# Value products of two attentions gathered by head, with operands split into high and low parts

**Profiler page.** One profiled execution on the slowest core, in us unless ns is written; L12 is line 12 of the kernel. 1 busy time (PEld: TensorE's weight loads), 2 busy tenths in 40 slices (PEclk: granted clock), 3 DMA queues, 4 the chain that ended last, 5 costly groups with the idle time before them and its releaser, 6 DMA issues.

```text
span 1855.5 us, 28464 instructions
## 1 busy us (share of the span) xinstructions
PE 1841.1 (99%) x11719; PEld 1504.7 (81%) x11719; DVE 1163.4 (63%) x1734; ACT 764.5 (41%) x1100; POOL 29.3 (2%) x72
## 2 busy tenths in 40 slices
PE   8999999999999999999999999999999999999999
PEld 6778778888888888777887788888887888788887
DVE  5865577777663373576788745445456787854634
ACT  5623435222222264534553344234453555334431
POOL 3000000100000000000000000000000000000000
PEclk9999999999999999999999999999999999999999
DMA  5220115333332422222222322252222222222232
GB/s 168 78 69 27 48 62 167 91 91 91 103 102 91 163 61 62 91 77 80 73 77 81 103 69 77 77 158 88 69 87 73 69 69 91 91 68 69 83 100 91
DMA packets 164889, 161.64 MB, mean 87 GB/s; under 512 B 14090, under 2 KB 146710, under 8 KB 164758
## 3 DMA queue, kind: packets, MB, share of 16 engines
q1 hardware_dynamic: 163916, 159.10, 27.7%
q10 hardware_dynamic: 842, 0.71, 0.1%
HBM read 157.69 MB, written 2.10 MB: 86 GB/s over the span
## 4 chain that ended last, share of the span: by engine, by line
PE 97%; DVE 1%; ACT 1%; issue 0%; DMA 0%; SPq 0%; DVEq 0%; ACTq 0%
PE psum L639 76%; PE psum L2150 6%; PE psum L629 2%; PE psum L2749 2%; PE psum L2726 1%; PE psum L2734 1%; PE psum L2698 1%; PE psum L574 1%; PE psum L1031 1%; PE psum L1016 1%; PE psum L1045 1%; PE psum L2842 0%; DMA x_first<-in_x_dram 0%; PE psum L583 0%; PE psum L2815 0%
## 5 line engine op out<-in xcount | busy, mean ns | idle before, releaser
L639 PE MATMUL psum<-h_hi,w_hi 128*128 128x512 f32 (+1 forms) x1440 | 571.6, 397 | 0.2
L639 PE MATMUL psum<-h_hi,w_lo 128*128 128x512 f32 (+1 forms) x1440 | 557.8, 387 | 0.0
L639 PE MATMUL psum<-h_lo,w_hi 128*128 128x512 f32 (+1 forms) x1440 | 557.4, 387 | 0.0
L426 DVE TENSOR_TENSOR w_lo<-w_raw,w_hi 128x2048 fp32r<-128x2048 f32 (+1 forms) x135 | 283.9, 2103 | 223.9 <-ACT w_hi L2947 214.3
L639 PEld LDWEIGHTS psum<-h_hi,w_hi 128*128 128x128 f32 x1440 | 270.2, 188 | 71.0 <-issue 12.2
L639 PEld LDWEIGHTS psum<-h_hi,w_lo 128*128 128x128 f32 x1440 | 270.3, 188 | 55.0
L639 PEld LDWEIGHTS psum<-h_lo,w_hi 128*128 128x128 f32 x1440 | 270.5, 188 | 51.5 <-issue 0.2
L2947 ACT ACTIVATE w_hi<-w_raw 128x2048 fp32r<-128x2048 f32 (+1 forms) x98 | 167.3, 1707 | 208.6 <-PE psum L639 203.1
L639 PE MATMUL psum<-w_hi,h_hi 128*128 128x512 f32 x352 | 139.2, 395 | 0.4 <-DVE h_lo L1863 0.4
L639 PE MATMUL psum<-w_hi,h_lo 128*128 128x512 f32 x352 | 137.1, 390 | 0.0
L639 PE MATMUL psum<-w_lo,h_hi 128*128 128x512 f32 x352 | 137.1, 389 | 0.0
(11 more groups left out here) (411 smaller groups left out, 2592.5 us busy)
## 6 DMA issues: line engine op xcount, KB each, us to landing
w_raw<-in_w_in_dram SPq DMA_DIRECT2D x162, 512.0 KB, 4.7
w_raw<-in_w_up_dram SPq DMA_DIRECT2D x40, 512.0 KB, 5.1
w_raw<-in_w_out_dram SPq DMA_DIRECT2D x24, 512.0 KB, 4.4
w_raw<-in_w_br_dram SPq DMA_DIRECT2D x48, 256.0 KB, 2.9
w_raw<-in_w_down_dram SPq DMA_DIRECT2D x22, 512.0 KB, 4.1
first_raw<-in_w_in_dram SPq DMA_DIRECT2D x8, 512.0 KB, 7.7
x_first<-in_x_dram SPq DMA_DIRECT2D x4, 512.0 KB, 5.4
up_raw<-in_w_up_dram SPq DMA_DIRECT2D x4, 512.0 KB, 7.2
```

Of the source, the lines that this page charges most:

```text
L426: eng.eng.tensor_tensor(m.wl[:, g % 2, 0:n], m.raw[:, g % 2, 0:n], m.wh[:, g % 2, 0:n].bitcast(F32), ALU.subtract).then_inc(eng.done, 1)
L639: last = pe.eng.matmul(out, a(k), b(k), start=(opens and k == 0 and i == 0), stop=(k == kt - 1 and i == 2), skip_group_check=ks is not None)
```

**Timings so far.**

| | before |
|---|---|
| time, median of 3 runs | 1856.82 us (1856.04 to 1856.89) |
| the profiled execution's own time | 1857.21 us |
| its span in the trace | 1855.5 us |
| PE busy | 1841.1 us (99%) |
| PEld busy | 1504.7 us (81%) |
| DVE busy | 1163.4 us (63%) |
| ACT busy | 764.5 us (41%) |
| chain of work that ended last | PE 97%, DVE 1%, ACT 1% |

**Task.**

```
# differential: lambda-weighted difference of two softmaxes
p = jax.nn.softmax(logits, axis=-1)
attn = (p[:, :, 0] - lam * p[:, :, 1]).astype(v.dtype)
return jnp.einsum('bhqs,bshd->bqhd', attn, v)
...
# sparse: softmax over the top-k keys of an indexer
p = jax.nn.softmax(logits, axis=-1).astype(v.dtype)
return jnp.einsum('bhqs,bqshd->bqhd', p, v_sel)
```

**Change tried.** For both attentions the value products are no longer made for each unit but once for each head, when its last unit (i = 0) is turned. ScalarE copies the turned probabilities into a high part laid out by key block, VectorE subtracts it from PSUM to get a low part; the values are split the same way (`v_hi`, `v_lo`). For each key block k, TensorE then multiplies high by high, low by high and high by low over the columns of all query blocks that see it: 512, 384, 256 and 128 columns, twelve products for a head. Bank 6 is free for the next unit's turn only when VectorE has read it. The gate's buffer `sq3` has two slots in place of four in these stages, since the room is used otherwise.

```diff
-    m.PT = take("probs_t", [P, 2, T])
+    m.pH = take("probs_t_hi", [P, 10, P], F32R)
+    m.pL = (take("probs_t_lo", [P, 7, P], F32R, over=o + 12 * KB), take("probs_t_lo2", [P, 3, P], F32R))
...
+    pt_at = (0, 4, 7, 9)
+    by_head = ("d", "s") if True else ("s",)
+    def pt_parts(i):
+        return [(k, min(2, i + 1 - k)) for k in range(0, i + 1, 2)]
...
-            turn(E, m, banks, (pf + "pt mm", u), 6, (pf + "pt", u), blocks)
+            turn(E, m, banks, (pf + "pt mm", u), 6, (pf + "pt lo" if pf in by_head else pf + "pt", u), blocks)
+
+        def head_values(u, pf):
+            h, i = units[u]
+            E.wait_ge(dve_done, E.at((pf + "pt lo", u)))
+            E.wait_ge(dve_done, E.at((pf + "v lo", h)))
+            o = start((pf + "pv", u), out_bank(u), (pf + "out", u))
+            for k in range(TT):
+                v = slice(P * h, P * h + P)
+                for n, (a, x) in enumerate(((m.vH[:, h, k, :], pt_row(k)), (m.vH[:, h, k, :], pt_row(k, True)),
+                                            (m.vL[:, k, v], pt_row(k)))):
+                    last = pe.matmul(o[:, P * k:T], a, x, start=(k == 0 and n == 0), stop=(k == TT - 1 and n == 2),
+                                     skip_group_check=True)
...
         def values(u, pf):
             h, i = units[u]
+            if pf in by_head:
+                if i == 0:
+                    head_values(u, pf)
+                return
...
         def probs_t(u, pf):
...
+                for k, n in pt_parts(i):
+                    act.activation(pt_blocks(k, n, i), PS[:, 6, P * k:P * k + P * n].rearrange("p (a b) -> p a b", a=n),
+                                   ACT.Copy).then_inc(act_done, 1)
+                    E.counted((pf + "pt hi", u, k))
+                E.alias((pf + "pt", u), (pf + "pt hi", u, k))
+                return
...
         def head_out(u, pf):
             h, i = units[u]
+            if pf in by_head and i:
+                return
...
+        def v_lo(h, pf):
+            E.wait_ge(act_done, E.at((pf + "v hi", h)))
+            dve.tensor_tensor(m.vL[:, :, c], m.V[:, :, c], m.vH[:, h, :, :].bitcast(F32), ALU.subtract).then_inc(dve_done, 1)
+        def probs_lo(u, pf):
+            E.wait_ge(act_done, E.at((pf + "pt", u)))
+            for k, n in pt_parts(i):
+                dve.tensor_tensor(pt_blocks(k, n, i, True), PS[:, 6, P * k:P * k + P * n].rearrange("p (a b) -> p a b", a=n),
+                                  pt_blocks(k, n, i).bitcast(F32), ALU.subtract).then_inc(dve_done, 1)
+        def by_head_parts(u, pf):
+            if pf in by_head:
+                probs_lo(u, pf)
+                if u % TT == 1:
+                    v_lo(u // TT, pf)
...
         for u in range(1, NU):
             p, i = mergeA + u // 2, u % 2
             if u + 1 < NU:
                 softmax_max(u + 1, "d")
+            by_head_parts(u, "d")
             if i == 0:
                 low(p + 1)
             if u + 2 < NU:
                 top(18 + u, 19 + u)
             if u + 1 < NU:
                 softmax_norm(u + 1, "d")
```

More of the change, by code:

```diff
@@ L2336, in lay_out_layers @@
     m.K = take("k_feats", [P, NH, T])
+    v = at[0]
     m.V = take("v_toks", [P, TT, BR])
+    m.vL = take("v_toks_lo", [P, TT, BR], F32R, over=v)
     m.dH = take("diff_hi", [P, NH, 2, T], F32R, over=mg)
@@ L2346, in lay_out_layers @@
     m.O = take("branch_out", [P, NH, T])
+    m.vH = take("v_toks_hi", [P, NH, TT, P], F32R, over=o)
     m.sq3 = take("squares3", [P, NH, T])
@@ L2509, in score, with pt_blocks, pt_row @@
         return m.sc[:, at:at + P * (i + 1)]
+    pt_at = (0, 4, 7, 9)
+    by_head = ("d", "s") if True else ("s",)
+    def pt_parts(i):
+        return [(k, min(2, i + 1 - k)) for k in range(0, i + 1, 2)]
+    def pt_blocks(k, n, i, lo=False):
+        a = pt_at[k] + i - k
+        if not lo:
+            t = m.pH
+        elif k >= 2:
+            t, a = m.pL[1], a - 7
+        else:
+            t = m.pL[0]
+        return t[:, a:a + (pt_at[k + 1] - pt_at[k] - 1) * (n - 1) + 1:max(1, (pt_at[k + 1] - pt_at[k] - 1) * (n - 1)), :]
+    def pt_row(k, lo=False):
+        t, a = (m.pH, pt_at[k]) if not lo else (m.pL[k // 2], pt_at[k] - 7 * (k // 2))
+        return t[:, a:a + TT - k, :].rearrange("p a b -> p (a b)")
     units = [(h, i) for h in range(NH) for i in (3, 2, 1, 0)]
@@ L2741, in turn_probs @@
             blocks = [m.Px[:, u % 2, 1 if pf == "s" else 0, P * k:P * k + P] for k in range(i + 1)]
-            turn(E, m, banks, (pf + "pt mm", u), 6, (pf + "pt", u), blocks)
+            turn(E, m, banks, (pf + "pt mm", u), 6, (pf + "pt lo" if pf in by_head else pf + "pt", u), blocks)
[10 more added lines that the diff above has]
+                                     skip_group_check=True)
+            last.then_inc(pe_done, 1)
+            E.counted((pf + "pv", u))
         def values(u, pf):
             h, i = units[u]
+            if pf in by_head:
+                if i == 0:
+                    head_values(u, pf)
+                return
             E.wait_ge(act_done, E.at((pf + "pt", u)))
@@ L3035, in exps, with v_hi @@
                     E.alias(("sread", u), ("sexp", u, 0))
+        def v_hi(pf):
+            for h in range(NH):
+                E.wait_ge(act_done, E.so_far())
+                E.wait_ge(act_done, E.at(("Levac", cv[1] if pf == "d" else bv[1], order(cv[1] if pf == "d" else bv[1])[-1])))
+                E.wait_ge(dve_done, E.at(("gla lo" if pf == "d" else "diff lo", h)))
+                act.activation(m.vH[:, h, :, :], m.V[:, :, P * h:P * h + P], ACT.Copy).then_inc(act_done, 1)
+                E.counted((pf + "v hi", h))
         def probs_t(u, pf):
-            vis = P * (units[u][1] + 1)
+            h, i = units[u]
+            vis = P * (i + 1)
             E.wait_ge(act_done, E.so_far())
             E.wait_ge(pe_done, E.at((pf + "pt mm", u)))
+            if pf in by_head:
+                if i == TT - 1 and h:
+                    E.wait_ge(pe_done, E.at((pf + "pv", u - 1)))
+                for k, n in pt_parts(i):
[4 more added lines that the diff above has]
+                return
             if u > 1:
@@ L3048, in head_out @@
             h, i = units[u]
+            if pf in by_head and i:
+                return
             E.wait_ge(act_done, E.so_far())
             E.wait_ge(pe_done, E.at((pf + "pv", u)))
+            if pf in by_head:
+                act.activation(m.O[:, h, :], PS[:, out_bank(u), :], ACT.Copy).then_inc(act_done, 1)
+                E.counted((pf + "out", u))
+                return
             act.activation(m.O[:, h, P * i:P * i + P], PS[:, out_bank(u), 0:P], ACT.Copy).then_inc(act_done, 1)
@@ L3058, in gate @@
             r = (p - base) // 2
-            if r >= 2:
+            narrow = "s" in by_head and base == mergeC or "d" in by_head and base == mergeA
+            slot, back = (i, 1) if narrow else (2 * (r % 2) + i, 2)
+            if r >= back:
                 E.wait_ge(act_done, E.so_far())
-                E.wait_ge(dve_done, E.at(("gated", base, 2 * (r - 2) + i)))
-            act.activation(m.sq3[:, 2 * (r % 2) + i, :], PS[:, bank(p, i), :], ACT.Tanh,
+                E.wait_ge(dve_done, E.at(("gated", base, 2 * (r - back) + i)))
+            act.activation(m.sq3[:, slot, :], PS[:, bank(p, i), :], ACT.Tanh,
                            scale=0.5).then_inc(act_done, 1)
@@ L3196, in scalar @@
         diff_hi(1)
+        v_hi("d")
         step(cz[1])
@@ L3236, in scalar @@
         step(bz[0])
+        v_hi("s")
         step(bz[1])
@@ L3444, in softmax_norm @@
             E.counted((pf + "normed", u))
+        def v_lo(h, pf):
+            E.wait_ge(dve_done, E.so_far())
+            E.wait_ge(act_done, E.at((pf + "v hi", h)))
+            c = slice(P * h, P * h + P)
+            dve.tensor_tensor(m.vL[:, :, c], m.V[:, :, c], m.vH[:, h, :, :].bitcast(F32), ALU.subtract).then_inc(dve_done, 1)
+            E.counted((pf + "v lo", h))
+        def probs_lo(u, pf):
+            h, i = units[u]
+            E.wait_ge(dve_done, E.so_far())
+            E.wait_ge(act_done, E.at((pf + "pt", u)))
+            if i == TT - 1 and h:
+                E.wait_ge(pe_done, E.at((pf + "pv", u - 1)))
+            for k, n in pt_parts(i):
+                dve.tensor_tensor(pt_blocks(k, n, i, True), PS[:, 6, P * k:P * k + P * n].rearrange("p (a b) -> p a b", a=n),
+                                  pt_blocks(k, n, i).bitcast(F32), ALU.subtract).then_inc(dve_done, 1)
+                E.counted((pf + "pt low", u, k))
+            E.alias((pf + "pt lo", u), (pf + "pt low", u, k))
+        def by_head_parts(u, pf):
+            if pf in by_head:
+                probs_lo(u, pf)
+                if u % TT == 1:
+                    v_lo(u // TT, pf)
         def gated(p, i):
@@ L3448, in gated @@
             r = (p - base) // 2
-            s, g = m.sq3[:, 2 * (r % 2) + i, :], m.mg[:, 2 * r + i, :]
+            narrow = "s" in by_head and base == mergeC or "d" in by_head and base == mergeA
```

(5 more changed lines are left out.)

**Outcome.** The kernel now needs 5.8% more time.

The kernel after the change takes 1963.92 us (median of four runs, 1959.05 to 1967.58) against 1856.43 us before (median of four runs beside it): a ratio of 1.0575, 95% interval 1.0562 to 1.0588, or 107.5 us more. The profiled execution's span is 1963.1 us.

The account below looks back on a forecast made before the run. The prediction took TensorE to bound the kernel before, with VectorE's new waits and work making TensorE wait: 1857 + 72 (differential attention) + 20 (sparse attention), about 1948 us, range 1890 to 1990.

Parts of the forecast that it names:

- the place of one step in VectorE's program: Low-part subtraction directly after the next unit's row maximum: VectorE stands through some 3 us until ScalarE's exponentials and copy.
- The wait a head: VectorE's waits for ScalarE's copy: estimated 9 us a head in the differential attention, 7.5 us in the sparse one.
- the differential head: Differential attention: VectorE 18.5 + 9 + 3 = 30.5 to 32 us against TensorE's 22; TensorE waits some 9, 72 over eight heads.
- The sparse attention: VectorE 11.3 + 7.5 + 3, about 22 us, near TensorE's period; uneven units cost perhaps 2.5 us a head, 20 us.
- The products: TensorE's value products: 2.24 us a head becomes about 1.7, saving 0.5 us a head, 8 us over sixteen heads.
- The strongest way to the other side: VectorE takes the waits in idle time, runs ahead during long gate panels; TensorE never starves: 1849 us; chance of faster 0.08.

**Why the prediction was right.**

The prediction was 1948 us, some 91 us above its base of 1857; measured were 1963.9 us, 107.5 us above the kernel before. Direction and mechanism held.

- **Main cause: the place of one step in VectorE's program.** The forecast said that VectorE, which subtracts the low parts directly after the next unit's row maximum, would stand until ScalarE had made the exponentials that need that maximum and then the copy. So it came: VectorE waited 129.3 us for that copy over the kernel. With the low parts moved behind the next unit's norming, and all work kept, the kernel took 1886.7 us in place of 1963.9: 77.2 of 107.5 us lie in that order. The kernel before with only such a wait put in, and no work, took 1913.8 us, 57 us more. What the wait costs beyond that comes only together with the new work and the new hand-over of bank 6, and no run takes those two apart.
- **The wait a head.** Forecast 9 us in the differential attention and 7.5 us in the sparse one; measured 10.2 us in one differential head, and 30.6 us over the first sparse attention, 7.65 us a head.
- **Mis-sized: the differential head.** The forecast took a stretch of 22 us for one head and added 9 + 3 us to the 18.5 us that VectorE was busy in it. A head is 23.3 us from maximum to maximum, with 19.7 us of VectorE. With 10.2 us of waits, 22.5 us of work (19.7 and 2.8 new) and 1.6 us of gaps, a head came to 34.0 to 34.3 us where 30.5 to 32 were forecast; the loss is 10.7 to 11.0 us a head, not 9. From the first logits to the last value products the two differential attentions lost 43.0 and 42.7 us, 85.7 us where 72 were forecast. That is most of the distance between forecast and result; 4.5 us more lie outside the four attentions, for which the sum had no term.
- **The sparse attention.** Forecast 20 us, measured 8.7 us in each of two layers, 17.4 us. That is 2.2 us a head where the forecast had 2.5; but the 2.5 had no row behind it ("perhaps"), so that it came so near is in part luck. Neither part costs much by itself there: the wait alone added 0.9 us a layer, the work with the wait moved away 1.2 us, both together 8.7 us. With the wait kept and the subtraction of the probabilities cut to two columns a block, about 6 and 5 us a layer stayed. So the wait with even little of the work costs far more than either alone; whether VectorE's lack of slack or the hand-over of bank 6 does it is not shown.
- **The products.** Forecast a gain of 0.5 us a head, measured 2.24 - 1.87 = 0.37 us, 6 us over sixteen heads. No run shows that gain in its time: no variant came below the kernel before, and in the differential attention TensorE waited for VectorE in each one that has these products.
- **Not foreseen: the end of each attention.** The last head's products need the last low parts, which VectorE makes after two rounds of the top-k and two gate steps (in the sparse attention after the gate steps alone); TensorE stood 4.21 us at the first of these ends, 11.3 us at all four, and behind the first it multiplied at the lower clock (0.63 us for a product of 512 columns, in place of 0.39). With the low parts later, making those low parts first brought the time from 1886.7 to 1875.3 us.
- **The strongest way to the other side**, VectorE taking the waits inside its idle time, failed in the differential attention: 19.7 us busy of 23.3 left 3.6 us for 10.2 us of waits.

What is left at 1875.3 us is mainly VectorE's own new work in the differential attention, 24.9 and 25.6 us a head against 23.3: with nearly all of that work left out, and the last low parts late, a head took 23.7 and 24.0 us and the time fell from 1886.7 to 1873.8 us. TensorE meets this work as a wait at its turns until VectorE has read bank 6. In the kernel at 1875.3 us:

```profile
PE psum L629 <- DVE probs_t_lo L3530: 12.7, 10, 1.8
```

With nearly all of the work left out, 4.6 us of that wait stayed. The two gains were not tried in one kernel; if they add, some 4 to 5 us stay. That wait is of this size, but no run takes the hand-over away.

The clock has a part that was not separated, and the forecast had no term for it. Over the kernel after, the mean granted clock was 0.979 where it had been 1.0, and TensorE was busy 37.1 us longer with cheaper products. This timeline of PE in the kernel after shows such a place:

```profile
929.54 0.39 PE L639 MATMUL psum<-y_hi,w_lo 128*128 128x512 f32 x1
933.51 0.69 PE L629 MATMUL psum<-ident,probs 128*128 128x128 f32 x2 [3.58 <-DVE probs L3511]
...
936.29 0.63 PE L639 MATMUL psum<-y_lo,w_hi 128*128 128x512 f32 x1
936.72 0.63 PE L639 MATMUL psum<-y_hi,w_lo 128*128 128x512 f32 x1
...
940.13 0.41 PE L639 MATMUL psum<-y_lo,w_hi 128*128 128x512 f32 x1
940.38 0.39 PE L639 MATMUL psum<-y_hi,w_lo 128*128 128x512 f32 x1
941.26 0.33 PE L629 MATMUL psum<-ident,probs 128*128 128x128 f32 x1 [0.50 <-DVE probs L3511]
```

After a wait of 3.58 us TensorE's products follow each other at 0.43 us in place of 0.23, and the granted clock from 936 to 938 is 0.50: its lower level (1.2 in place of 2.4 GHz). From 943 to 945 it is 1.00 again. A shorter wait was followed by it too: in the kernel with the low parts later, TensorE stood 1.79 us until 929.11, and its granted clock from 930 to 932 was 0.50. The Trainium skill, on the page "TensorE: Matmul & The Clock Gate", section "What's actually happening", says that the throttled state is the default and that activity releases it; the trace agrees: products run from 933.51 on, and at 940.13 they are back at full speed.

Inside the attention a part of that is hidden, since TensorE waits for VectorE anyway: after the panel that ran slowly here, TensorE still stood 0.50 us until VectorE released the next turn (941.26). At the end of the first attention it is not hidden: TensorE goes from the last products straight on to its next panel. How much of the 37.1 us is hidden in all, no run shows.

**What to carry to other kernels.**

Before a step is put into an engine's fixed program, look up what its input waits for on the other engine: a step placed right behind the step that produces X, and needing something that the other engine makes only after it has consumed X, makes the two engines wait for each other in turn instead of overlapping, as VectorE and ScalarE did here. Place such a step where the engine had to wait for that neighbour anyway; here one moved call was worth 77 us. And look separately at the last turn of a loop, where work that was harmless filler stands in front of the one thing that the next engine needs.

**What the runs showed of the hardware.**

An engine can set the pace at a low busy share: VectorE was busy 22.5 of 34.3 us in a differential head, 62% over the span, and TensorE stood 49.7 us over the kernel until VectorE had normed the probabilities for its turns. The Trainium skill, "Perfetto Trace Analysis", section "Identifying the Most-Contended Engine", calls the busy share of VectorE a fair measure of how near it is to its limit; here it fell, from 19.7 of 23.3 us in a head (85%) to 22.5 of 34.3 us (66%), as VectorE began to hold TensorE up, and only the waits showed it. Cutting an operation's width does not cut its time in proportion: the subtraction of 256 columns took 0.42 us, that of two columns 0.16 us.
